# Index products between the tiles of units 3 and 4, sample scores in four column groups, page numbers read later

**Profiler page.** How to read it: one execution, slowest core, us unless ns; L and a number is a source line. 1 busy time by engine, 2 the same in 40 slices (tenths; PEclk the granted TensorE clock), 3 DMA queues, 4 the chain that set the end, 5 groups by cost and what they waited for, 6 DMA issues and landing times.

```text
span 1202.1 us, 24762 instructions
## 1 busy us (share of the span) xinstructions
PE 1157.5 (96%) x9294; PEld 1064.4 (89%) x9294; DVE 890.4 (74%) x1759; ACT 558.9 (46%) x1012; POOL 92.3 (8%) x141
## 2 busy tenths in 40 slices
PE   8999988999999999999999999899999999999995
PEld 4959844589999999999999988699999999999995
DVE  2279999857899488597677766768895795795676
ACT  2342158844654353443334566744642443543334
POOL 4425400200000000000510000000000000000000
PEclk9999989999999999999999999999999999999998
DMA  7599480043223324233533221141223223233222
GB/s 214 181 283 291 150 255 23 21 156 108 71 71 107 88 87 140 71 100 112 157 92 104 83 63 42 32 147 63 71 75 120 87 106 95 82 106 105 90 86 71
DMA packets 64048, 132.38 MB, mean 110 GB/s; under 512 B 7835, under 2 KB 36667, under 8 KB 63819
## 3 DMA queue, kind: packets, MB, share of 16 engines
q1 hardware_dynamic: 47899, 115.16, 29.9%
q10 hardware_dynamic: 12688, 9.31, 2.6%
q0 software_dynamic: 3360, 6.56, 1.7%
HBM read 126.46 MB, written 9.79 MB: 113 GB/s over the span
## 4 chain that ended last, share of the span: by engine, by line
PE 78%; DVE 14%; ACT 2%; issue 2%; SPq 2%; DMA 1%; ACTq 0%; DVEq 0%
PE PS L704 34%; PE PS L901 20%; PE PS L736 12%; PE PS L1219 3%; PE PS L1031 2%; PE PS L987 2%; PE PS L972 2%; SPq L479 2%; PE PS L1001 1%; DVE SC L2477 1%; DVE MX L2475 1%; DVE PB L2303 1%; DVE MSK L2486 1%; DMA KVX<-cacheV 1%; DVE YA L2162 1%
## 5 line engine op out<-in xcount | busy, mean ns | idle before, releaser
L704 PE MATMUL PS<-XH,WHI 128*128 128x260 f32 x1088 | 221.5, 285 | 0.7 <-DVE XL L2346 0.7
L704 PE MATMUL PS<-XH,WLO 128*128 128x260 f32 x1088 | 219.1, 283 | 0.0
L704 PE MATMUL PS<-XL,WHI 128*128 128x260 f32 x1088 | 218.8, 283 | 0.0
L704 PEld LDWEIGHTS PS<-XH,WHI 128*128 128x128 f32 x1088 | 167.5, 188 | 5.9 <-issue 4.8
L704 PEld LDWEIGHTS PS<-XH,WLO 128*128 128x128 f32 x1088 | 167.6, 188 | 0.0
L704 PEld LDWEIGHTS PS<-XL,WHI 128*128 128x128 f32 x1088 | 167.3, 188 | 0.0
L1281 ACT ACTIVATE WHI<-WRAW 128x1024 fp32r<-128x1024 f32 x72 | 76.2, 1059 | 178.5 <-PE PS L704 138.5
L1823 DVE TENSOR_TENSOR WLO<-WRAW,WHI 128x1024 fp32r<-128x1024 f32 x64 | 79.2, 1238 | 98.4 <-ACT WHI L1281 98.3
L901 PE MATMUL PS<-HH,RNH 128*128 128x260 f32 x384 | 109.0, 284 | 2.5 <-DVE RNL L1963 2.4
L901 PE MATMUL PS<-HL,RNH 128*128 128x260 f32 x384 | 108.4, 282 | 0.0
L901 PE MATMUL PS<-HH,RNL 128*128 128x260 f32 x384 | 108.3, 282 | 0.0
(11 more groups left out here) (349 smaller groups left out, 2790.0 us busy)
## 6 DMA issues: line engine op xcount, KB each, us to landing
WRAW<-wall SPq DMA_DIRECT2D x168, 512.0 KB, 3.6
bias_skewed<-bias_seq SPq DMA_DIRECT2D x4, 1280.0 KB, 18.3
BT<-bias_skewed ACTq DMA_DIRECT2D x3, 1024.0 KB, 9.0
X<-xT SPq DMA_DIRECT2D x4, 520.0 KB, 6.6
X<-xT SPq DMA_DIRECT2D x1, 2080.0 KB, 11.3
yT<-X SPq DMA_DIRECT2D x8, 260.0 KB
KVB<-cacheK SPq DMA_DIRECT2D x16, 128.0 KB, 3.1
KVX<-cacheK SPq DMA_DIRECT2D x16, 128.0 KB, 3.3
```

Of the source, the lines that this page charges most:

```text
L704: mm = pe.matmul(PS[:, 2 * slot + g, 0:TG], tile, x[:, k, TG * g:TG * g + TG], start=(k == 0 and w is w_hi and x is hi), stop=(k == KT - 1 ...
```

**Starting point.**

| what | value |
|---|---|
| time, median of 3 runs | 1205.6 us (1205.0 to 1206.72) |
| the profiled execution's own time | 1203.8 us |
| its span | 1202.1 us |
| PE busy | 1157.5 us (96%) |
| DVE busy | 890.4 us (74%) |
| ACT busy | 558.9 us (46%) |
| POOL busy | 92.3 us (8%) |
| DMA | 132.38 MB, mean 110 GB/s |

**Task.**

```python
def dsa_attend(q, qi, wi, q_pos, idx_keys, gather_kv, topk, table):
    s = jnp.einsum('bqhe,bse->bqhs', qi, idx_keys)            # 8 index heads of 64
    score = jnp.einsum('bqhs,bqh->bqs', jax.nn.relu(s), wi) * IDX_SCALE
    score = jnp.where(admissible[None], score, NEG)
    _, idx = lax.top_k(score, topk)                           # prompt 128, samples 256
    k_sel, v_sel = gather_kv(idx)
    ...                                                       # softmax attention over these keys
```

**Change tried.**

- The index products are reordered (heads 0 to 5 of all three query tiles, then heads 6 and 7) and stand in groups of four or two: 18 of them in unit 3, six in unit 4, none in unit 5. Unit 3 waits for the third eviction (`ev_act` 3) at its start, the products of heads 6 and 7 for the fourth.
- ACT makes `KIT` and `WB` ahead of its wait for unit 2. On DVE the low part of unit 5 moves behind 18 of the items; the low part of unit 6 and the sample queries move behind all 24 and two rounds of the top-8 search. The rounds ahead of the digits stay ten.
- The sample scores of the four pairs of samples go to four groups of 32 output partitions in place of one accumulation in 64; the relu and the sums then have 128 partitions.
- ACT reads its page numbers for the value pages ahead of its wait for unit 9, no longer ahead of the relu of the sample scores.

```diff
+INDEX_ITEMS = [(t, h) for hs in (range(6), range(6, IDXH)) for t in range(1, QT) for h in hs]
+INDEX_AT = {3: {0: (0, 4), 1: (4, 8), 3: (8, 12), 4: (12, 16), 6: (16, 18)},
+            4: {1: (18, 22), 4: (22, 24)}}
...
+                    if h == 6:
+                        pe.wait_ge(ev_act, 4)
...
-                        mm = pe.matmul(PSF[0:HD, 2048 + c0:2048 + c1],
-                                       QB[:, HD * c:HD * c + HD], IK[:, c, c0:c1],
-                                       start=(c == 0), stop=(c == 3))
+                        r = slice(32 * c, 32 * c + 32)
+                        mm = pe.matmul(PSF[r, 2048 + c0:2048 + c1], QB[:, r], IK[:, c, c0:c1],
+                                       start=True, stop=True)
...
-                if u == 5:
+                if u == 3:
                     pe.wait_ge(kit_ev, 2)
                     pe.wait_ge(wb_ev, 1)
-                    pe.wait_ge(ev_act, 4)
+                    pe.wait_ge(ev_act, 3)
...
-                if u == 5:
-                    between = {k: (lambda k=k: index_scores(3 * k, 3 * k + 3))
-                               for k in range(KT)}
+                if u in INDEX_AT:
+                    between = {k: (lambda n0=n0, n1=n1: index_scores(n0, n1))
+                               for k, (n0, n1) in INDEX_AT[u].items()}
... ScalarE
-                if u == 5:
-                    for n, (t, h) in enumerate(items):
+                if u == 2:
+                    act.wait_ge(kit_mm, 1)
+                    nc.scalar.activation(KIT[:, 0:512], PS[:, 4, :], ACT.Copy
...
+                if u in INDEX_AT:
+                    for n in range(*((0, 18) if u == 3 else (18, 24))):
...
+                if u == 9:
+                    numbers = page_numbers(act, 2, V_HALF + V_LATE)
                 if u == 6:
-                    numbers = page_numbers(act, 2, V_HALF + V_LATE)
... VectorE
-            for u in range(2, 6):
+            for u in range(2, 5):
                 low_part(u, u % 2)
...
             for n, (t, h) in enumerate(items):
-                if n == 8:
-                    low_part(6, 0)
-                if n == 16:
-                    sample_queries()
+                if n == 18:
+                    low_part(5, 1)
...
-            prompt_rounds(10)
+            prompt_rounds(2)
+            low_part(6, 0)
+            sample_queries()
+            prompt_rounds(6)
             low_part(7, 1)
+            prompt_rounds(2)
```

More of the change, by code:

```diff
@@ L202, in one_hot @@
     return (np.arange(NB_)[:, None] == bucket(dist)[None, :]).astype(np.float32)
-C_ID, C_ONE, C_CAUS, C_WIN, C_WD, C_BLK, C_SAM, C_END = 0, 128, 256, 384, 640, 704, 832, 840
+C_ID, C_ONE, C_CAUS, C_WIN, C_WD, C_BLK, C_SAM, C_END = 0, 128, 256, 384, 640, 768, 896, 904
 H_SEQ, H_DEC, H_WIN, H_END = 0, 640, 640 + 1025, 640 + 1025 + 128
@@ L218, in constants @@
     for b in range(DB):
-        c[b, C_WD + 8 * b:C_WD + 8 * b + 8] = 1.0
+        at = C_WD + 32 * (b // 2) + 8 * (b % 2)
+        c[b, at:at + IDXH] = 1.0
         c[NH * b:NH * b + NH, C_SAM + b] = 1.0
@@ L282, in program @@
         IK = place("IK", [P, 4, 1025], at=hw)
-        SR = place("SR", [HD, 1025], at=hw + 4104)
+        SR = place("SR", [P, 1025], at=hw + 4104)
         ORD = place("ORD", [P, 1025], at=hw + 4104)
@@ L352, in program @@
         SND = place("SND", [P, 1])
-        WB = place("WB", [HD, P])
+        WB = place("WB", [P, P])
         HSF = place("HSF", [P, 16])
@@ L357, in program @@
         IND = place("IND", [P, 1])
-        WD = place("WD", [DB, HD])
+        WD = place("WD", [DB, P])
         PT = place("PT", [1, 64], I32)
@@ L1041, in _ @@
             pe.wait_ge(x_lo, 1)
-            items = [(t, h) for t in range(1, QT) for h in range(IDXH)]
+            items = INDEX_ITEMS
             spans = ((0, 512), (512, 1024), (1024, 1025))
@@ L1093, in _ @@
                     pe.wait_ge(seq_ev, 1)
-                    pe.transpose(PS[0:HD, 6, 0:DB], WD[:], CST[0:DB, 0:DB]).then_inc(kit_mm, 1)
-                if u == 5:
+                    pe.transpose(PS[:, 6, 0:DB], WD[:], CST[0:DB, 0:DB]).then_inc(kit_mm, 1)
+                if u == 3:
                     pe.wait_ge(kit_ev, 2)
                     pe.wait_ge(wb_ev, 1)
-                    pe.wait_ge(ev_act, 4)
+                    pe.wait_ge(ev_act, 3)
                 if u == 6:
@@ L1652, in _ @@
             nc.scalar.activation(KSD[:], KMV[:, :, 1], ACT.Sqrt, bias=EPSC[:]).then_inc(ksd, 1)
-            items = [(t, h) for t in range(1, QT) for h in range(IDXH)]
+            items = INDEX_ITEMS
             for u in range(STATIC_UNITS):
-                if u == 5:
-                    for n, (t, h) in enumerate(items):
+                if u == 2:
+                    act.wait_ge(kit_mm, 1)
+                    nc.scalar.activation(KIT[:, 0:512], PS[:, 4, :], ACT.Copy
+                                         ).then_inc(kit_ev, 1)
+                    nc.scalar.activation(KIT[:, 512:520], PS[:, 5, 0:DB], ACT.Copy
+                                         ).then_inc(kit_ev, 1)
+                    nc.scalar.activation(
+                        WB[:].rearrange("p (b h) -> p b h", b=DB),
+                        PS[:, 6, 0:DB].rearrange("p (b o) -> p b o", o=1).broadcast_to(
+                            [P, DB, NH]), ACT.Copy).then_inc(wb_ev, 1)
+                if u in INDEX_AT:
+                    for n in range(*((0, 18) if u == 3 else (18, 24))):
+                        t, h = items[n]
                         act.wait_ge(is_mm, n + 1)
@@ L1662, in _ @@
                                              ).then_inc(is_relu, 1)
+                if u == 9:
+                    numbers = page_numbers(act, 2, V_HALF + V_LATE)
                 if u == 6:
-                    numbers = page_numbers(act, 2, V_HALF + V_LATE)
                     for n, (c0, c1) in enumerate(((0, 512), (512, 1024), (1024, 1025))):
                         act.wait_ge(ds_mm, n + 1)
-                        nc.scalar.activation(SR[:, c0:c1], PSF[0:HD, 2048 + c0:2048 + c1],
+                        nc.scalar.activation(SR[:, c0:c1], PSF[:, 2048 + c0:2048 + c1],
                                              ACT.Relu).then_inc(ds_relu, 1)
@@ L1685, in _ @@
                                          ).then_inc(ev_act, 1)
[L1686 to L1695, removed]
                 if u == 3:
@@ L2382, in _ @@
             V.tensor_copy(IDR[:], ident).then_inc(idr_ready, 1)
-            V.tensor_tensor(WD[:].rearrange("p (b h) -> p b h", b=DB),
-                            NAT[0:DB, 4:5, HD:HD + IDXH].broadcast_to([DB, DB, IDXH]),
-                            CST[0:DB, C_WD:C_WD + HD].rearrange("p (b h) -> p b h", b=DB),
+            V.tensor_tensor(WD[:].rearrange("p (b h) -> p b h", h=IDXH),
+                            NAT[0:DB, 4:5, HD:HD + IDXH].broadcast_to([DB, P // IDXH, IDXH]),
+                            CST[0:DB, C_WD:C_WD + P].rearrange("p (b h) -> p b h", h=IDXH),
                             ALU.mult).then_inc(wd_ready, 1)
@@ L2423, in sample_queries @@
                 dve.wait_ge(ev_act, 4)
-                qv = QB[:, 0:320].rearrange("p (c x) -> p c x", x=80)
+                qv = QB[:, 0:P].rearrange("p (c x) -> p c x", x=32)
                 for half in range(2):
```

**Effect.** The kernel now needs 1.3% more time.

| | before | after |
|---|---|---|
| time, median of 4 runs each | 1205.3 us (1204.48 to 1206.72) | 1221.69 us (1219.97 to 1221.93) |
| ratio to before | | 1.013 (95% interval 1.0111 to 1.0148) |
| span of the profiled execution | 1202.1 us | 1219.9 us |
| VectorE makes the samples' mask (`MSK`) | 138.27 us | 154.35 us |
| copy of the bias table issued | 75.82 us | 88.35 us |

The change makes the kernel 1.3% slower, 16.4 us between the medians. In the profiles 16.1 us are there when the mask is made.

What follows compares the result with a forecast made beforehand. PE was taken to set the pace up to unit 9, with a chain of waits through DVE to SP's value pages from 75 us; losses of 5 + 3 = 8 us, less a little, made 6.5 us: 1212 us, range 1199 to 1218.

Steps and rivals of the forecast that it cites:

- The scores in four column groups save 4.5 us on TensorE: Sample scores on TensorE: 7.49 us would fall to about 3 us, 4.5 us gained.
- The index products save 2 us by groups of four and give back 3 by new waits: Index products on TensorE: grouping saves about 2 us over 24; waits for evictions give back about 3 us.
- Unit 6 starts 4.5 us earlier: TensorE at unit 6: it should start about 4.5 us earlier.
- The bias copy goes out 9 us later: SyncE: unit 6's later low part delays unit 8's load and the bias copy about 9 us, to 85 us.
- a copy that runs with fewer rivals: Bias copy: less competing DMA traffic takes a little off the 8 us loss, leaving 6.5 us.
- The copy's end costs at unit 10, 5 us: Unit 10: its load waits for the copy, high part at 117 to 120 us, start some 5 us later.
- The page numbers cost 3 us ahead of unit 11: ScalarE behind unit 8: the 5.85 us reading, hidden before, holds up unit 11's high part about 3 us more.
- The mask and the value pages follow: Digits, mask and value pages: they come later by 5 + 3 = 8 us, less a little, 6.5 us.

Runs made afterwards that it cites:

- the two edits in one kernel: Changed kernel with the bias copy issued ahead of unit 8's load and page numbers read ahead of the sample scores' relu: 1209.19 us.

**Why the prediction had the right sign and less than half the size.**

1212 us with a range of 1199 to 1218 was predicted, 1221.7 measured: 16.4 us of loss where 6.5 had been forecast. (A unit is a block of 128 weight columns that TensorE multiplies in order; its high part is made by ScalarE, its low part by VectorE or GpSimd, and TensorE needs both.) In the order of the prediction's points:

- **The scores in four column groups save 4.5 us on TensorE.** They saved 5.5 (7.49 to 1.97 us). With this part alone put into the kernel before, the time did not change (ratio 1.0003, 0.9984 to 1.0023): ScalarE read page numbers for 5.8 us ahead of the relu, and TensorE waited 4.3 us for it. Only with the page numbers out of the way did the scores come earlier, at 90.51 us, where ScalarE took them in the kernel before at 94.57 us:

```profile
94.57 1.03 ACT L1670 ACTIVATE DS<-PS 128x1025 f32<-128x1025 f32 x1 [2.81 <-PE PS L1071]
```

- **The index products save 2 us by groups of four and give back 3 by new waits.** TensorE waited 2.5 us ahead of unit 3 and 1.1 us in unit 4, as read from the code, but its granted clock fell to 0.54 to 0.61 from 54 to 58 us, which was not in the sum. ScalarE could start unit 7's high part, with unit 5 done, at 85.2 us against 83.3 before: about 2 us lost and not 1.
- **Unit 6 starts 4.5 us earlier.** Near: its first weight matmul came 3.9 us earlier (86.94 against 90.83 us). The prediction's own terms, 4.5 and 2 gained and 3 given back, add up to 3.5 and not to 4.5.
- **The bias copy goes out 9 us later.** The step was right and short: 12.5 us, 88.35 against 75.82. The load of unit 8, ahead of it in SyncE's list, needs the low part of unit 6, which now stands behind all index products, and no other work took the DMA time: the engines were 90% busy from 64 to 84 us before and 55% after. The prediction also took off 1.5 us for a copy that runs with fewer rivals; it took 26.4 us against 26.7, so nothing came of that.
- **The copy's end costs at unit 10, 5 us.** This is the step that failed, in its place and in its size. The prediction went from the copy to the load of unit 10, which SyncE holds until the copy has landed, and passed over the load of unit 9. That load is issued directly behind the copy in the same queue and landed 1.2 us behind the copy's end, 21.9 us after its issue. In the kernel before it went out 15 us behind the copy's last part, with 5.5 us of the copy to go, and landed after 6.6 us. TensorE stopped 11.3 us ahead of unit 9 and then ran 5.4 us at half clock, and unit 10 started 10.8 us later than before (129.03 against 118.19 us). The path that the prediction did follow was too short as well. The load of unit 10 went out at 115.37 us and landed 7.3 us later, and the low part was done at 126.7 us, 8.5 us after unit 10 had started in the kernel before; nothing waited for it, as unit 9 ended only at 129.0 us. Even with the copy issued at 85 us, the times before (26.7 us for the copy, 9.7 from its end to the high part) give 121.4 us for that high part and not 117 to 120; it came at 122.72. No run had the load of unit 9 in time with the copy as late, so what that load adds to the wait for unit 10 is open; the trace leaves 8.5 of the 10.8 us to unit 10 by itself, as an estimate. The lines are SyncE's load of unit 9 with its time to landing in the kernel before, TensorE's start of unit 10 there, and GpSimd's low part of unit 10 in the changed kernel:

```profile
L539 SPq DMA_DIRECT2D WRAW<-wall x1: 354/354/354, 97.1 to 97.1; - x1
...
DMA to landing us min/median/max: 6.6/6.6/6.6
```

```profile
118.19 0.35 PE L1080 MATMUL PS<-IND,CST 128*128 128x1 f32 x2 [0.56 <-DVE IND L2488]
```

```profile
123.86 2.82 POOL L667 TENSOR_TENSOR WLO<-WRAW,WHI 128x256 fp32r<-128x256 f32 x4 [3.44 <-ACT WHI L1288]
```

- **The page numbers cost 3 us ahead of unit 11.** The wait was there, 4.5 us, and unit 11 then took 7.3 us and not 5.8, its first half at the lower clock. With the reading put back alone the kernel took 1215.3 us, 6.4 under the changed one.
- **The mask and the value pages follow.** Held: the mask was made 16.1 us later, and far behind the change, at ScalarE's table load (681.53 us before, 696.11 after), the changed kernel was 14.6 us behind.

**The main cause** is the later bias copy. Held back by 10.9 us in the kernel before, with nothing else changed, it cost 8.1 us (1213.7 against 1205.6) and stopped TensorE for 8.1 us ahead of unit 9. Moved ahead of the load of unit 7 in the changed kernel, it gave back 8.8 us (1212.9). Moved by one place only, ahead of the load of unit 8, it gave back 4.9 us, and the wait, 6.3 us, moved to unit 8. The second cause is the place where ScalarE reads the page numbers, 6.4 us. Together these are 14.5 of the 16.4 us; the two edits in one kernel gave back 12.5 (1209.2).

The sum of the stops, from the profiles: TensorE ended unit 8 2.6 us earlier than before, waited 11.3 us, and took 2.7 us longer for unit 9 (9.1 against 6.3; 2.4 of it in its first half, 5.35 us at half clock against 2.9). It gained 1.4 us at unit 10 (6.3 us against 7.7, as VectorE had its digits ready), waited 4.5 us, and took 1.5 us longer for unit 11. That is 16.1 us, as at the mask.

The Trainium skill, page "DMA: Bandwidth & Descriptors", section "Queues, rings and completion order", says that each DMA engine takes the descriptors of one queue row in order and goes round between the rows packet by packet, SyncE and ScalarE having a row each. The trace agrees: while the copy ran, 128 KB loads issued by ScalarE at 96 to 100 us landed within 7.4 to 9.6 us, and GpSimd's in 7.0 to 7.6 us, while the 512 KB load behind the copy took 21.9. The size of a load does not explain it: SyncE's own 128 KB page loads, behind the copy and that weight load, were issued at 100.0 to 104.1 us and took 13.2 to 15.5 us. Two of the same size went out 0.4 us apart, and the shorter time is ScalarE's (SyncE's alone shows 15.5):

```profile
L484 SPq DMA_DIRECT2D KVX<-cacheK x1: 568/568/568, 100.0 to 100.0; - x1
...
L484 ACTq DMA_DIRECT2D KVI<-cacheK x1: 358/358/358, 100.4 to 100.4; - x1
...
DMA to landing us min/median/max: 9.6/12.5/15.5
```

No run here issued the weight load from another engine, so the order in the queue is not separated from the share of bandwidth that a queue gets.

Open: 2 to 4 us that no run isolates. By the times it is 16.4 less 14.5; in the profiles the kernel with both edits is still 3.7 us behind the one before at the table load near 681 us, out of 14.6. The moved index products are what is left, but they were not tried alone. The profiled spans differ by 17.8 us. The last 3.3 us of that come between 681 and 1190 us, most of it near 764 to 784 us, where the changed kernel's granted clock was 0.86 and 0.80 and the one before kept 1.00. That is no mark of the change: the kernel before with the column groups alone went from 0.3 to 3.3 us behind between its table loads of 682 and 784 us, at a granted clock of 0.94 and 0.89 from 740 to 780 us, and its median time did not differ. What sets it off was not looked into.

**What to carry to other kernels.**

When work is moved to another place, follow every in-order list that waits for it, also those the diff does not touch: here a later low part on VectorE held a weight load, and with it a 5 MB DRAM to DRAM copy that stood behind it in the list. Then ask what stands directly behind such a copy in the same queue, and not only who waits for its semaphore. A gain in TensorE time is worth only as much as the next in-order engine lets through: the same column groups were worth 0 us behind one list of register reads, and moving that list off the relu put it ahead of a weight unit, where it cost 6.4 us net.

**What the runs showed of the hardware.**

- A load of 512 KB that takes 3.6 to 9.0 us elsewhere between 60 and 125 us, before and after the change, landed 18.5 to 23.6 us after its issue when it stood behind the copy (5 MB in four parts, about 26 us in all), in six kernels with the copy issued at 62.8 to 88.8 us. Each time it landed 1.2 to 1.8 us after the copy had. So did the load of unit 9 in the kernel before, 1.1 us after: it took only 6.6 us because the copy had 5.5 us to go. Engines busy at a share of 1.0 did not delay ScalarE's loads in the same way, 7.4 to 9.6 us for 128 KB against 13.2 to 15.5 for SyncE's.
- Waits of TensorE cost more than their length: 2.7 us more at unit 9 behind 11.3 us of waiting, 1.5 us more at unit 11 behind 4.5 us. These are the windows of the changed kernel around unit 9, with PE's busy time, the granted clock, the DMA share and GB/s:

```profile
109.00:111.00 2.00, 0.00 (x0) 1.00 1.05 259
111.00:113.00 2.00, 0.00 (x0) 0.86 1.07 233
113.00:115.00 2.00, 0.00 (x0) 0.50 1.00 344
...
121.00:123.00 2.00, 2.00 (x11) 0.50 1.08 367
123.00:125.00 2.00, 2.00 (x11) 0.50 0.87 294
125.00:127.00 2.00, 2.00 (x15) 0.72 0.44 132
127.00:129.00 2.00, 2.00 (x19) 1.00 0.71 182
```

  The clock fell to 0.50, that is from 2.4 to 1.2 GHz, while the engine idled, and rose again after it had been busy from 120 us on; 11 matmul starts fit into 2 us in place of 19. The Trainium skill, page "TensorE: Matmul & The Clock Gate", part 1, gives the same two levels for an idle and a busy engine; the trace agrees.
- Four column groups of 32 ran side by side: 24 instructions in 1.97 us, where one group of 64 columns had taken 7.49, a factor of 3.8. The Trainium skill, page "TensorEngine Tiling (Array Packing)", section "Key Properties", says that tiles work independently of each other; the trace agrees.
